# Attention matmuls of one hybrid layer, ordered by array half instead of alternating halves

## The diff under test

The loops over the four groups `g` and the two halves `par` change places in `scores` and `pv_product`: all four matmuls of half 0 come first, then the four of half 1. In `scores` each half now waits for its own half of the buffer and signals `scored` itself; VectorE waits for the second of these signals.

```diff
-        scored = signal("scores_multiplied", 4)
+        scored = signal("scores_multiplied", 8)
...
                 def scores(c):
                     k0, nk = key_span(c)
-                    if c == 0:
-                        pe.wait_ge(*rope_read.at(l, 6))
-                    else:
-                        pe.wait_ge(*score_read.at(l, 2 * c))
-                    for g in range(4):
-                        for par in range(2):
-                            rows = slice(64 * par, 64 * par + 64)
+                    for par in range(2):
+
+                        if c == 0:
+                            pe.wait_ge(*rope_read.at(l, 5 + par))
+                        else:
+                            pe.wait_ge(*score_read.at(l, 2 * c - 1 + par))
+                        rows = slice(64 * par, 64 * par + 64)
+                        for g in range(4):
                             last = mm(acc[:, par, g * P:g * P + nk],
                                       q_rows[rows, c, 2 * g * CHUNK:2 * (g + 1) * CHUNK],
                                       KT[rows, g, k0:k0 + nk], start=True, stop=True)
-                    last.then_inc(scored.sem, 1)
+                        last.then_inc(scored.sem, 1)
...
-                    for g in range(4):
-                        for par in range(2):
+                    for par in range(2):
+                        for g in range(4):
                             last = mm(dst[64 * par:64 * par + 64, g * P:g * P + P], v[:, 64 * g:64 * g + 64],
                                       prob_t(c)[:, 4 * par + g, :], start=True, stop=True)
                     last.then_inc(pv.sem, 1)
...
-                    dve.wait_ge(*scored.at(l, c + 1))
+                    dve.wait_ge(*scored.at(l, 2 * c + 2))
```

## The computation

```python
for l in range(DEPTH):                     # DEPTH = 2, SEQ = 256, D_MODEL = 1024
    xn = rmsnorm(x, pre_mix_g[l])
    proj = xn @ w_in[l]                    # lru_x, lru_gate, q, k, v, two merge gates
    y_a = rglru_branch(...) @ w_pa[l]
    y_b = swa_sink_attention(q, k, v, cos, sin, attn_sinks[l]) @ w_pb[l]
    mixed = (gate_a * y_a + gate_b * y_b) @ w_o[l]
    x = x + rmsnorm(mixed, post_mix_g[l])
    h = rmsnorm(x, pre_ffn_g[l])
    f = (jax.nn.silu(h @ w_ffn_gate[l]) * (h @ w_ffn_up[l])) @ w_ffn_down[l]
    x = x + rmsnorm(f, post_ffn_g[l])

# swa_sink_attention, after the rotary step, per chunk c and head:
s = jnp.einsum("bcqhgd,bckhd->bhgcqk", qc, k_band) * (1.0 / math.sqrt(HEAD_DIM))
p = jax.nn.softmax(jnp.concatenate([s, sink], axis=-1), axis=-1)[..., :-1]
o = jnp.einsum("bhgcqk,bckhd->bcqhgd", p, v_band)
```

## Baseline

| | |
|---|---|
| time, median of 3 | 848.87 us (848.09 to 849.18) |
| profiled execution, its own time | 849.18 us |
| span of the profile | 847.4 us |
| TensorE matmul busy (PE) | 810.7 us, 96% |
| TensorE weight load busy (PEld) | 683.9 us, 81% |
| VectorE busy (DVE) | 536.4 us, 63% |
| ScalarE busy (ACT) | 418.3 us, 49% |
| mean granted TensorE clock | 0.993 |

### One profiled run, no edit

The page is one execution under the profiler, slowest core; times in us unless marked ns, Lnnn a source line. Parts: engine busy times, 40 slices in busy tenths (PEclk is TensorE's granted clock), DMA queues, the critical chain, the costliest instruction groups (busy, mean ns, idle before and its releaser), DMA issues.

```text
span 847.4 us, 10305 instructions
## 1 busy us (share of the span) xinstructions
PE 810.7 (96%) x4217; PEld 683.9 (81%) x4217; DVE 536.4 (63%) x544; ACT 418.3 (49%) x540; POOL 58.3 (7%) x125
## 2 busy tenths in 40 slices
PE   3799999999989999999989999999998999999996
PEld 2599899888867888888868988988887788888885
DVE  5597699546585455545487859975566645544642
ACT  5355787643354344433353678765336334443331
POOL 6411000000010000000020300000001000000000
PEclk9899999999999999999999999999999999999998
DMA  8566445544445665564428845544453475655511
GB/s 291 159 209 239 149 149 172 177 149 160 139 154 200 201 240 198 185 202 162 149 61 259 300 149 164 168 166 150 153 194 100 158 264 184 213 173 189 186 50 50
DMA packets 79998, 148.59 MB, mean 175 GB/s; under 512 B 7120, under 2 KB 27728, under 8 KB 79952
## 3 DMA queue, kind: packets, MB, share of 16 engines
q1 hardware_dynamic: 79536, 147.93, 52.8%
q10 hardware_dynamic: 416, 0.02, 0.0%
HBM read 146.88 MB, written 1.05 MB: 175 GB/s over the span
## 4 chain that ended last, share of the span: by engine, by line
PE 87%; DVE 4%; POOL 3%; ACT 2%; issue 2%; DMA 1%; POOLq 0%; SPq 0%; DVEq 0%; ACTq 0%
PE work L574 16%; PE work L576 16%; PE work L575 16%; PE acc L574 7%; PE acc L575 7%; PE acc L576 7%; PE work L566 4%; PE work L568 4%; PE work L567 4%; ACT weights_hi L848 1%; PE work L706 1%; DVE q_tok L1182 1%; PE acc L637 1%; POOL mean_square_eps L447 1%; ACT k_tok L851 1%
## 5 line engine op out<-in xcount | busy, mean ns | idle before, releaser
L1175 DVE TENSOR_TENSOR weights_lo<-weights_raw,weights_hi 128x2048 fp32r<-128x2048 f32 x134 | 306.5, 2292 | 169.8 <-ACT weights_hi L848 169.4
L848 ACT ACTIVATE weights_hi<-weights_raw 128x2048 fp32r<-128x2048 f32 x134 | 256.3, 1915 | 228.6 <-PE work L576 128.7
L574 PE MATMUL work<-weights_hi,act_a_hi 128*128 128x512 f32 x544 | 215.0, 395 | 5.2 <-DVE weights_lo L1175 3.5
L576 PE MATMUL work<-weights_hi,act_a_lo 128*128 128x512 f32 x544 | 212.1, 390 | 0.0
L575 PE MATMUL work<-weights_lo,act_a_hi 128*128 128x512 f32 x544 | 212.0, 390 | 0.0
L574 PEld LDWEIGHTS work<-weights_hi,act_a_hi 128*128 128x128 f32 x544 | 102.1, 188 | 28.3 <-DVE weights_lo L1175 4.8
L576 PEld LDWEIGHTS work<-weights_hi,act_a_lo 128*128 128x128 f32 x544 | 102.1, 188 | 21.5
L575 PEld LDWEIGHTS work<-weights_lo,act_a_hi 128*128 128x128 f32 x544 | 102.2, 188 | 20.4
L574 PE MATMUL acc<-weights_hi,act_b_hi 128*128 128x512 f32 x240 | 94.3, 393 | 0.0
L576 PE MATMUL acc<-weights_hi,act_b_lo 128*128 128x512 f32 x240 | 93.5, 390 | 0.0
L575 PE MATMUL acc<-weights_lo,act_b_hi 128*128 128x512 f32 x240 | 93.4, 389 | 0.0
(11 more groups left out here) (161 smaller groups left out, 867.0 us busy)
## 6 DMA issues: line engine op xcount, KB each, us to landing
weights_raw<-in_w_in SPq DMA_DIRECT2D x44, 1024.0 KB, 5.5
weights_raw<-in_w_ffn_down SPq DMA_DIRECT2D x22, 1024.0 KB, 4.9
weights_raw<-in_w_ffn_gate SPq DMA_DIRECT2D x20, 1024.0 KB, 5.1
weights_raw<-in_w_ffn_up SPq DMA_DIRECT2D x20, 1024.0 KB, 5.2
weights_raw<-in_w_pa SPq DMA_DIRECT2D x8, 1024.0 KB, 5.0
weights_raw<-in_w_pb SPq DMA_DIRECT2D x8, 1024.0 KB, 5.0
weights_raw<-in_w_o SPq DMA_DIRECT2D x8, 1024.0 KB, 4.9
weights_raw<-in_w_ffn_gate SPq DMA_DIRECT2D x4, 512.0 KB, 4.1
```

What stands on the lines that cost most here:

```text
L574: mm(dst, xh, wh, start=first, stop=False)
L576: return mm(dst, xl, wh, start=False, stop=final)
L848: activate(w_hi[:, SLOT[n], :], raw[:, n % RAW, :], ACT.Copy).then_inc(hi_done.sem, 1)
L1175: v.tensor_tensor(w_lo[:, SLOT[n], :], raw[:, n % RAW, :], bits(w_hi[:, SLOT[n], :]), ALU.subtract).then_inc(split_done.sem, 1)
```

## A guess before measuring

TensorE, busy 96% of the span, was taken to bound the kernel. Scores +3.9 us and V products +6.3 us made +10.2 us, less about 1 us of panel waits: 858.0 us, range 851.0 to 862.5.

## On the chip

Slower: a run takes 0.78% more time than it did.

The changed kernel takes 854.93 us (854.8 to 856.17, 4 runs) against 848.48 us before: a ratio of 1.0078, with a 95% interval of 1.0063 to 1.0092 (5.3 to 7.8 us longer).

The account below looks back on a forecast made before the run.

Parts of the forecast that it names:

- In four in a row of one half nothing overlaps.: Score and V matmuls in attention: four in a row of one half do not overlap, each record taking the full 0.109 us.
- Score calls of 128 keys: +3.9 us.: Six score calls of chunks 1 to 3: each goes from 1.09 to 1.74 us, +0.65, in all +3.9 us.
- Chunk 0: nothing.: Score call of chunk 0, 64 keys: already 1.04 us, 0.065 a record, more than half of 0.109, so left unchanged.
- About 1 us back from the waits for weight panels.: VectorE's weight pipeline can run ahead; of TensorE's 3.5 us waiting for panels in four places, about 1 us comes back.
- TensorE is the bound: Attention stretch: TensorE is busy 96% of the span and alone in the chain, so local losses reach the end almost in full.
- The signal after each half brings nothing: Half-way signal in scores: no gain, as VectorE waits for both halves and TensorE waits for no score buffer.
- The strongest way to the other side: Half-array matmuls are cheap by shape, not neighbour; order changes nothing, 848.9 us; chance of within 0.2% was 0.12.

## Review

### Why the prediction was right, and where its sum was wrong

**The cause.** The change takes away most of the overlap of matmuls in opposite halves of TensorE's array, and the stretch is bound by TensorE, so the loss reaches the end. Alternating, matmul records start two every 0.11 us and up to six are open at once; in a run of one half they start one every 0.11 us and up to three are open. A score call of 128 keys went from 1.09 to 1.64 us, one of 64 keys from 1.04 to 1.53, and a pair of V products from 1.90 to 2.50. With the score order alone the kernel took 852.73 us (+4.1), with the V order alone 851.01 us (+2.4), and the whole change costs 6.45 us. In the score calls each half also writes its own part of the buffer `acc`, so alternating the halves alternated the place of the output too; the V products, whose halves write the same buffer, lose the overlap as well. The Trainium skill states the mechanism in "TensorEngine Tiling (Array Packing)", section Key Properties: tiles work independently, and different tiles can run weight loads and matmuls at the same time. This trace agrees for opposite halves, with up to six open records against up to three.

**The range.** The prediction was 858.0 us with a range of 851.0 to 862.5; the time was 854.93, slower, for the reason given. Its increase of 9.1 us was nonetheless 2.7 us more than the measured one, and four terms of its sum were off:

- *"In four in a row of one half nothing overlaps."* This is the step that failed. Within a run the records do start 0.109 us apart, but at each change of half TensorE starts the new half while three records of the old one still have to start. In a score call the first record of half 1 starts 0.33 us before the last of half 0. For V products the prediction priced each at 0.95 + 0.79 us without overlap and came to +6.3 us; it was +2.4 us (+0.60 per pair). Without any overlap a pair would take 1.90 + 16 x 0.109 = 3.64 us. It took 2.50, since a pair has three changes of half, one of them between the two products, and each hides (3.64 - 2.50) / 3 = 0.38 us. With the two products taken together, one change in place of three, a pair took 3.26 us and the kernel 858.18 us, against 849.42 us for the kernel before in the same series; with runs of two matmuls nearly everything overlapped, and a pair took 1.95 us, the kernel 850.08.
- *Score calls of 128 keys: +3.9 us.* It was 6 x 0.55 = 3.3 us. The price was near for two errors that offset each other. The prediction set a whole call to 16 x 0.109 = 1.74 us and forgot the entry and exit around it, which are in the 1.09 us: without any overlap a call would take 1.09 + 8 x 0.109 = 1.96 us. It also left out the 0.32 us that the one change of half hides.
- *Chunk 0: nothing.* It was 2 x 0.49 = +1.0 us. The prediction took the 0.065 us per record of this call as too long for overlapped matmuls of half the size. But the trace has pairs every 0.11 us there too, plus entry and exit, just as for twice the keys. What the score records of both sizes share is the weight load of 128 columns, 182 to 188 ns a record. The Trainium skill puts the time of a weight load down to its columns alone, columns / 1.2 ns ("TensorE: Matmul & The Clock Gate", section LDWEIGHTS (loading the stationary operand)), an estimate of 107 ns for these. The 182 to 188 ns of the records are longer than that, and the 0.11 us from one start to the next in the 64-key call fit it. The V products speak against it as the only cause: their loads have 64 columns and take 133 to 137 ns, and their records within a half still start every 0.11 us. No run here changed the columns of the load by themselves, so what sets this pace stays open.
- *About 1 us back from the waits for weight panels.* Nothing came back: those waits are 3.5 us in four places in both traces.

That the forecast came this near is in part luck. The first two terms were 4.5 us too high, the last two 2.0 us too low. And with its own premise of no overlap at all carried through, with entry and exit and with chunk 0, the sum would have been 8 x 0.87 + 4 x 1.74 = +13.9 us, more than twice the 6.45 us measured.

**What was right.** TensorE is the bound, and the whole local loss reaches the end: the rows sum to 6.7 us and the kernel lost 6.45. The signal after each half brings nothing, as VectorE waits for both halves: with a wait and a signal for each half but alternating order, the kernel took 848.45 us against 848.61. The strongest way to the other side, a cost by shape and not by neighbour, is excluded by the two runs of one order alone, whose matmuls are the same.

### What to carry to other kernels

Where matmuls use half of TensorE's array, put those of opposite halves next to each other in the program. The order by halves, four at a time, cost 0.49 to 0.55 us for each group of eight fp32 score matmuls and 0.60 us for each sixteen of the V products. It brought nothing in return, as the work behind it needs both halves. If the order must be by half, keep runs short: two matmuls a run cost 0.10 us a score call in place of 0.55. And when you price lost overlap, add the missing steps to the measured piece (for a score call 1.09 + 8 x 0.109 = 1.96 us), so that entry and exit stay in it, and take off what each change of half still hides (0.32 us there, which gives the measured 1.64).

### What the runs showed of the hardware that was not expected

- TensorE lets a matmul of the free half start ahead of earlier ones of the occupied half. In the changed kernel, the record that carries the signal of half 0 starts after ten others of its score call, of which only seven come before it in the program. The Trainium skill ("TensorE: Matmul & The Clock Gate", section The mechanism) says that matmuls start and end in strict program order; for starts in different halves this measurement decides otherwise. The same holds against the description of the kernel above, that TensorE runs its instructions in program order. Ends are modelled in the profile, so of them nothing is said.
- How far ahead it goes is bounded: in runs of four and of eight matmuls the new half starts with three records of the old half still to start, and no earlier. That hid 0.32 us in a score call of 128 keys and 0.38 us in V products, with runs of four as with runs of eight, whose pair took 3.26 us. Why it is three stays open.
- A score call of 64 keys takes 1.04 us and one of 128 keys 1.09 us; ordered by half 1.53 and 1.64 us. Half the keys save 5 to 7%.
